# Gathers of 128 rows split into 121 and 7 or 126 and 2 rows, at four places of seven heads

## The edit

At places 8 to 11 of heads 0 to 6 of the last tile the gather is made by two instructions that fill the same slot: the first takes the upper 121 rows (place 8) or 126 rows (places 9 to 11), the second the remaining 7 or 2. The row numbers of the second instruction are first copied, by four small DMAs a head from SyncE's queue, to partitions from 0 on (`low_id`, two buffers that the heads use in turn). A split slot counts two turns of its semaphore.

```diff
+PARTED = {(NT - 1) * SEL + TOPK * h + 8 + j: 126 if j else 121 for h in range(PH - 1) for j in range(4)}
...
-        turns[slot] += 1
+        turns[slot] += 2 if n in PARTED else 1
...
+        low_id = [at(94.9375 + 0.03125 * i, 8).bitcast(U32) for i in range(2)]
...
+            def low_ids(h):
+
+                sp.wait_ge(*linked(NT - 1, h, 11))
+                if h >= 2:
+                    last_ = (NT - 1) * SEL + TOPK * (h - 2) + 11
+                    sp.wait_ge(pair_in[PAIR_AT[last_][0]], 16 * PAIR_AT[last_][1])
+                for n in PARTED:
+                    if n // TOPK == (NT - 1) * PH + h:
+                        low, c = P - PARTED[n], n % SEL
+                        sp.dma_start(low_id[h % 2][0:low, c % 8:c % 8 + 1], eid[(NT - 1) % 2][P - low:, c:c + 1]).then_inc(s["low_odd" if h % 2 else "low_even"], 16)
+
             for i in range(NT):
 
+                if i == NT - 2:
+                    low_ids(0)
+                    low_ids(1)
+                if i == NT - 1:
+                    for h in range(2, PH - 1):
+                        low_ids(h)
...
-                if n < SINGLE:
+                if n in PARTED:
+                    up = PARTED[n]
+                    first, low = eid[i % 2][0:up, c:c + 1], low_id[c // TOPK % 2][0:P - up, c % 8:c % 8 + 1]
+                    pool.wait_ge(s["low_odd" if c // TOPK % 2 else "low_even"], 64 * (c // TOPK // 2 + 1))
+                    pool.indirect_dma_start(pair_row[slot][0:up], None, peer_uv, bass.IndirectOffsetOnAxis(ap=first, axis=0)
+                                            ).then_inc(pair_in[slot], 16)
+                    pool.indirect_dma_start(pair_row[slot][up:], None, peer_uv, bass.IndirectOffsetOnAxis(ap=low, axis=0)
+                                            ).then_inc(pair_in[slot], 16)
+                elif n < SINGLE:
```

More of the change, by code:

```diff
@@ L493, in layer_kernel @@
             "h2_rdy", "h2p_rdy", "e_out", "u_free", "v_free",
-            "linked", "weighed", "gel_rdy", "z_clear", "e_head", "recip", "gel4", "scaled", "spread", "y_half", "y_out", "last_out", "stored")}
+            "linked", "weighed", "gel_rdy", "z_clear", "e_head", "recip", "gel4", "scaled", "spread", "low_even", "low_odd", "y_half", "y_out", "last_out", "stored")}
         def filled(kind, t, i=0, slot=0):
```

## What the kernel has to compute

```python
def peer_ffn(h, w_q, keys1, keys2, u_tab, v_tab):
    ...
    expert_id = jnp.take_along_axis(cand_id, pos, axis=-1)
    gate = jax.nn.softmax(top_score, axis=-1)
    ...
    def block(args):                       # 128 tokens
        xb, idb, gb = args
        u_sel = u_tab[idb].astype(jnp.float32)
        act = jax.nn.gelu(jnp.einsum('tkd,td->tk', u_sel, xb.astype(jnp.float32)), approximate=False)
        return jnp.einsum('tk,tkd->td', gb * act, v_tab[idb].astype(jnp.float32))
```

## Baseline

| what | value |
|---|---|
| median of 3 runs | 1666.74 us (1666.49 to 1668.12) |
| profiled execution | 1666.37 us, span 1664.6 us, mean granted TensorE clock 0.918 |
| busy share: TensorE, VectorE, ScalarE, GpSimd | 82%, 63%, 21%, 47% |
| queue of the gathers (q0) | 115,776 packets, 536.92 MB, 80.0% of 16 engines' span |
| gathers of u, v and joined rows | 292, 292 and 220 |
| chain that ended last | DMA 46%, TensorE 29%, VectorE 11%, GpSimd 6% |

### One profiled run, no edit

The page is one execution under the profiler, slowest core; times in us unless marked ns, Lnnn a source line. Parts: engine busy times, 40 slices in busy tenths (PEclk is TensorE's granted clock), DMA queues, the critical chain, the costliest instruction groups (busy, mean ns, idle before and its releaser), DMA issues.

```text
span 1664.6 us, 17811 instructions
## 1 busy us (share of the span) xinstructions
PE 1359.2 (82%) x5996; PEld 780.5 (47%) x5996; DVE 1050.4 (63%) x2838; ACT 347.7 (21%) x784; POOL 776.1 (47%) x847
## 2 busy tenths in 40 slices
PE   7999998898899978967859895677877877767887
PEld 6899676764456655632306460122333333323333
DVE  3725249877666989976655766444665666676553
ACT  3321321111342322011000020111222222222221
POOL 3000015676776557765565777445433343333340
PEclk9999999998998999987869998799989999999899
DMA  4222817999999999999999999999999999999994
GB/s 154 77 102 114 302 32 267 384 411 410 410 409 409 410 394 409 409 408 412 399 413 367 408 409 411 418 417 418 421 420 421 421 422 421 422 421 421 421 422 187
DMA packets 130316, 599.48 MB, mean 360 GB/s; under 512 B 15921, under 2 KB 15921, under 8 KB 97457
## 3 DMA queue, kind: packets, MB, share of 16 engines
q0 software_dynamic: 115776, 536.92, 80.0%
q1 hardware_dynamic: 14256, 61.15, 9.5%
q10 hardware_dynamic: 192, 0.26, 0.0%
HBM read 596.18 MB, written 2.10 MB: 359 GB/s over the span
## 4 chain that ended last, share of the span: by engine, by line
DMA 46%; PE 29%; DVE 11%; POOL 6%; issue 5%; ACT 3%; DVEq 1%; ACTq 0%; SPq 0%; POOLq 0%
DMA arena<-in_peer_uv,arena 20%; DMA arena<-in_peer_u,arena 14%; DMA arena<-in_peer_v,arena 12%; PE psum L1070 7%; PE psum L1014 5%; PE psum L775 4%; DVE arena L1759 4%; PE psum L1051 3%; POOL arena L709 3%; POOL arena L697 2%; PE psum L773 2%; PE psum L995 1%; DVE arena L1426 1%; ACT arena L1333 1%; PE psum L981 1%
## 5 line engine op out<-in xcount | busy, mean ns | idle before, releaser
L1759 DVE CUSTOM_DVE_ANT_0 arena<-arena,psum 128x1024 f32<-128x1024 f32 x512 | 623.2, 1218 | 418.9 <-DMA arena<-in_peer_uv,arena 246.8
L1070 PE MATMUL psum<-arena 128*128 128x512 f32 x896 | 430.7, 638 | 98.8 <-ACT arena L1333 98.8
L697 POOL DMA_INDIRECT arena<-in_peer_u,arena x288 | 273.7, 950 | 365.5 <-PE psum L838 226.1
L1051 PE MATMUL psum<-arena 128*32 128x512 f32 x1152 | 275.2, 718 | 137.4 <-DMA arena<-in_peer_v,arena 133.3
L729 POOL DMA_INDIRECT arena<-in_peer_uv,arena x220 | 206.4, 938 | 332.6 <-PE psum L1070 289.7
L1070 PEld LDWEIGHTS psum<-arena 128*128 128x128 f32 x896 | 177.7, 203 | 355.4 <-issue 219.0
L709 POOL DMA_INDIRECT arena<-in_peer_v,arena x288 | 271.6, 943 | 143.8 <-issue 75.4
L1051 PEld LDWEIGHTS psum<-arena 128*32 128x32 f32 x1152 | 47.4, 119 | 312.0 <-DMA arena<-in_peer_v,arena 227.1
L1333 ACT ACTIVATE arena<-arena 128x128 f32<-128x128 f32 x224 | 71.5, 389 | 307.8 <-DVE arena L1745 307.8
L775 PE MATMUL psum<-arena 128*128 128x256 f32 x512 | 118.5, 387 | 1.8 <-DVE st L1468 1.7
L1014 PEld LDWEIGHTS psum<-arena 128*128 128x128 f32 x1024 | 115.6, 192 | 7.9 <-issue 7.7
(11 more groups left out here) (243 smaller groups left out, 1354.1 us busy)
## 6 DMA issues: line engine op xcount, KB each, us to landing
arena<-in_w_in SPq DMA_DIRECT2D x28, 1024.0 KB, 5.0
arena<-in_w_out SPq DMA_DIRECT2D x16, 512.0 KB, 7.5
arena<-in_peer_w_q SPq DMA_DIRECT2D x16, 512.0 KB, 14.7
arena<-in_peer_w_q SPq DMA_DIRECT2D x8, 1024.0 KB, 14.5
arena<-in_peer_u,arena POOLq DMA_INDIRECT x292, 13.1
arena<-in_peer_v,arena POOLq DMA_INDIRECT x292, 15.8
arena<-in_peer_uv,arena POOLq DMA_INDIRECT x220, 27.3
arena<-in_x SPq DMA_DIRECT2D x4, 512.0 KB, 5.1
```

What stands on the lines that cost most here:

```text
L697: pool.indirect_dma_start(row, None, u_d, bass.IndirectOffsetOnAxis(ap=eid[i % 2][:, c:c + 1], axis=0)).then_inc(landed, 16)
L1051: mm = pe.matmul(bank[6 + half][group * UK:(group + 1) * UK], zrows[k % 2][:, z0:z0 + ZW], row[:, half * 512:(half + 1) * 512], start=Fals ...
L1070: mm = pe.matmul(bank[y_bank[i][half]], diag_w[q % 2][:, j], row[:, D + half * 512:D + (half + 1) * 512], start=False, stop=c == SEL - 1, ...
L1759: dve.tensor_tensor_reduce(row, row, h2p[i], 1.0, 0.0, ALU.mult, ALU.add, dots[:, c:c + 1]).then_inc(s["u_free"], 1)
```

## Forecast, written ahead of the run

The gathers' transfers were taken to bind the last tile; 9 us of one engine's lag, less 1.9 us for extra rows and 1 us for closing gathers, gave about 6 us earlier: 1661 us, range 1656 to 1669.5 us.

## On the chip

The changed kernel takes 1820.92 us (median of 9 runs, 1806.56 to 1825.43) against 1666.62 us before (median of 10), about 154 us slower. The profiled execution took 1795.99 us, its span is 1794.2 us, 129.6 us more than before. What follows compares the two profiles. The nine other executions of the changed kernel took 11 to 29 us longer than the profiled one; no trace shows where they lost that.

The account below looks back on a forecast made before the run.

Parts of the forecast that it names:

- What bounds the kernel: Last tile: the gathers' transfers bind, sixteen DMA engines together moving 422 GB/s, 26.4 GB/s each.
- One engine behind the others: End of the last tile: one DMA engine runs some 8 to 10 us behind the other fifteen.
- How the rows are dealt: Split gathers: eight rows to an engine, last one short; 91 rows, about 28 us of work, leave that engine.
- the gain of 6 us: Kernel's end: 9 us of lag, less 1.9 us extra rows, less 1 us closing gathers, about 6 us earlier.
- What a row costs in other hands: Rows moved to other engines: 0.31 us per 8 KB row at 26 GB/s, 1.9 us for about six rows each.
- What was called free: GpSimd's 28 more gathers, 26 us, fit in 197.3 us of idle time; small loads come well before their gathers.
- The way to a slower end: Straggler another engine or other dealing: 1.9 us extra rows, 1 to 2 us closing packets, near 1670 us; slower 0.17.

## Afterwards

### Why the prediction was wrong

The prediction was 1661 us, from 1656 to 1669.5, with 0.66 for faster; the kernel took 1820.92 us.

**What bounds the kernel: right.** It was read that the transfers set the time in the last tile, with all engines at 422 GB/s together. The change shows it from the other side: as the rate fell to 240 to 313 GB/s in most of the seven heads, the span grew by 129.6 us.

**One engine behind the others: right, and not what decided.** From the rate of one engine left over in the last 8 us the prediction took one engine to be 8 to 10 us late. The landings of the kernel before bear that out: of the 16 of its last joined gather, fifteen come within 3.8 us and the last at 12.3 us, 8.5 us behind the others; for the gathers that landed between 1500 and 1567 us it was 7.6 to 7.7 us.

**How the rows are dealt: wrong.** The prediction took eight rows to an engine with the last engine left short, so that 91 rows would leave the late engine. The gathers' queue has 117,344 packets instead of 115,776, and by that count 121 rows go to 11 engines by 11 and 126 to 14 by 9, with 4-byte packets on the idle engines: 224 more such packets a head, which that dealing gives and the assumed one (128) does not. Nothing ahead of the result showed how a gather of other than 128 rows is dealt, so the gain of 6 us hung on a guess. The dealing alone is far too small for the outcome: at 0.31 us a row, engines with 11 or 9 rows instead of 8 would cost at most 1.9 us a head, 13 us in all, an estimate.

**What a row costs in other hands: this is the step that failed.** A row was priced at 0.31 us whichever engine carries it. That it is not is the main cause of the outcome: with the rows dealt otherwise, 6,646 of the 17,210 packets of 8 KB after 1300 us took over 400 ns, 599 at their median, where before the median was 313; the time above 314 ns a packet, summed and divided by 16 engines, is 128.0 us beside the 129.6 us that the profiled execution lost. Gathers of 128 rows in their neighbourhood were stretched too: at least 3,062 of those packets are theirs. Even shares do not help: with all split places cut into 64 and 64 rows, four to each of 16 engines, the kernel took 1811.22 us; into 112 and 16 rows, 1801.68 us. The 121 and 126 rows without the 7 and 2 took 1805.90 us, in one execution.

**What was called free: right.** The 28 more gathers on GpSimd, the small loads and the waits: with all of them kept, but each split place fetched as 128 u rows and 128 v rows, the kernel took 1668.07 us, 1.0006 of the time before (0.9995 to 1.0017).

**The way to a slower end: named and mispriced.** "The rows are dealt out otherwise" stood in the prediction as the strongest way to a slower end, at 3 to 4 us for extra rows and closing packets; it cost 154 us, because the price counted rows at 0.31 us each and not how much longer all packets around them take.

**What stays open.** Shown is that, with gathers of other than 128 rows in the stream, thousands of packets take about twice as long, those of whole gathers nearby among them. That the engines meet on a shared path to SBUF is the theory behind it, argued and not shown. The Trainium skill, page "SBUF — State Buffer", section "Door 1: The DMA port swizzle", gives SBUF 16 ports, half of them for partitions 0 to 63 and half for 64 to 127. For 64 rows on 16 engines that means two engines to a port, and the stretched packets of 605 ns at the median with 64 and 64 rows agree with it. For 16 neighbouring partitions it means four engines to a port. With one place of each of seven heads cut into eight gathers of 16 rows (1710.93 us, one execution) the stretched packets had a median of 600 ns, and none after 1300 us was over 1.0 us; that does not agree, perhaps because the engines do not come to the same gather at the same moment. No run separates that. Nor was it tried whether relieving the late engine alone would bring the 6 us that were forecast for it.

### What to carry to other kernels

In a stream of gathers that keeps the transfers saturated, the number of rows of each gather decides how many engines carry it and how many rows each; here every cut by rows, 28 places or 7, made many packets about twice as long, those of whole gathers nearby among them. Price such a change by the length of the packets, not by the bytes that each engine gets, and try one short gather before building a plan on how rows are dealt. To cut a gather in two, cut its columns and leave all 128 rows in each part: here that cost nothing (1668.07 us, a ratio of 1.0006).

### What the runs showed of the hardware that was not expected

- A DMA share of 1.02 went with 221 GB/s, and one of 1.01 with 421 in the same kernel: the share counts time in packets, and packets of 599 ns fill an engine's time as those of 313 ns do.
- A gather of 121 or 126 rows keeps all sixteen engines' queues in the count: an engine without rows gets a 4-byte packet for each row that a busy engine carries (116,448 packets with the large parts alone, as worked out before that run).
- With 64 and 64 rows one engine fell 42.3 us behind the first on a whole gather; in the kernel before, the last landing of the gathers after 1500 us came 11.1 to 12.3 us after the first.
- Seven places cut into gathers of 16 rows cost 45.7 us (one execution of each kernel), 6.5 us a place; the change's 28 places cost 5.5 us each (154 / 28).
